# RMS norm with token-partition sums: a Newton reciprocal root on 128x4 values, spread by fp32 matmuls

## The edit

The squares become the stationary operand, in pieces of 128 tokens, and one column of ones the moving one, so that the sums of 512 tokens come out as 128x4 values with the tokens on the partitions. The reciprocal root of these is taken on DVE: an integer start value and three Newton steps. Then one fp32 matmul for each 128 tokens, with the column broadcast as stationary operand and the identity as moving one, spreads the values over all partitions into PSUM, where the multiplications read them. The root on ACT and the reciprocal over 128x512 are gone.

```diff
--- before.py
+++ after.py
@@ -528,22 +528,47 @@
         def gain(gi, kc):
             return sp[:, SP_G + gi * 8 + kc:SP_G + gi * 8 + kc + 1]
 
+        def tsx(out, in0, s1, s2, op0, op1, r, w):
+            S.op("dve", lambda e: e.tensor_scalar(out=out, in0=in0, scalar1=s1, scalar2=s2, op0=op0, op1=op1), r, w)
+
+        nst = rtmp[:, 0:80].rearrange("p (a b) -> p a b", a=2)
+        nstb = [Buf("nst0"), Buf("nst1")]
+        ncnt = [0]
+        I32 = mybir.dt.int32
+
+        def rsq(v, y, t, bufs):
+            ts(t.bitcast(I32), v.bitcast(I32), 1, None, ALU.logical_shift_right, ALU.bypass, bufs, bufs)
+            ts(y.bitcast(I32), t.bitcast(I32), -1, 0x5f3759df, ALU.mult, ALU.add, bufs, bufs)
+            for _ in range(3):
+                tt(t, y, y, ALU.mult, bufs, bufs)
+                tt(t, t, v, ALU.mult, bufs, bufs)
+                ts(t, t, -0.5, 1.5, ALU.mult, ALU.add, bufs, bufs)
+                tt(y, y, t, ALU.mult, bufs, bufs)
+
         def rmsnorm(cx, gi, to_x=False):
             NT = cx.NT
-            bk, bb, _ = pb()
+            nch = NT // 128
+            ni = ncnt[0] % 2
+            ncnt[0] += 1
+            n_ = nst[:, ni, :]
+            nb = [nstb[ni]]
+            bk, bb, bi = pb(hold=True)
             for kc in range(KC):
                 s = kc % 2
                 act(sq[:, s, :NT], cx.xT[:, kc, :NT], AF.Square, [cx.xb[kc]], [sqb[s]])
-                mm(bk[:, :NT], ones_bf, sq[:, s, :NT], kc == 0, kc == KC - 1, [sqb[s], cbb], [bb])
-            act(rtmp[:, :NT], bk[:, :NT], AF.Sqrt, [bb], [rtmpb], bias=EPS, scale=1.0 / D)
-            recip(rstd[:, :NT], rtmp[:, :NT], [rtmpb], [rstdb])
+                for c in range(nch):
+                    mm(bk[:, c:c + 1], sq[:, s, c * 128:(c + 1) * 128], ones_bf[:, 0:1], kc == 0 and c == 0, kc == KC - 1 and c == nch - 1, [sqb[s], cbb], [bb])
+            release(bi)
+            ts(n_[:, 0:nch], bk[:, 0:nch], 1.0 / D, EPS, ALU.mult, ALU.add, [bb], nb)
+            rsq(n_[:, 0:nch], n_[:, 8:8 + nch], n_[:, 16:16 + nch], nb)
+            b2, bb2, _ = pb()
+            for c in range(nch):
+                mm(b2[:, c * 128:(c + 1) * 128], n_[:, 8 + c:9 + c].broadcast_to([128, 128]), ident_f, c == 0, c == nch - 1, nb + [cfb], [bb2])
             for kc in range(KC):
-                if to_x:
-                    stt(cx.xT[:, kc, :NT], cx.xT[:, kc, :NT], gain(gi, kc), rstd[:, :NT], ALU.mult, ALU.mult,
-                        [cx.xb[kc], rstdb, spb], [cx.xb[kc]])
-                else:
-                    stt(cx.hT[:, kc, :NT], cx.xT[:, kc, :NT], gain(gi, kc), rstd[:, :NT], ALU.mult, ALU.mult,
-                        [cx.xb[kc], rstdb, spb], [cx.hb[kc]])
+                dst = cx.xT if to_x else cx.hT
+                db = cx.xb if to_x else cx.hb
+                stt(dst[:, kc, :NT], cx.xT[:, kc, :NT], gain(gi, kc), b2[:, :NT], ALU.mult, ALU.mult,
+                        [cx.xb[kc], bb2, spb], [db[kc]])
 
         def ffn(cxs, l):
             A.reset()
```

## What the kernel has to compute

```python
def rms_norm(x, g):
    xf = x.astype(jnp.float32)
    y = xf * lax.rsqrt(jnp.mean(xf * xf, axis=-1, keepdims=True) + RMS_EPS)
    return (y * g.astype(jnp.float32)).astype(x.dtype)
...
    for layer in range(DEPTH):
        hp = rms_norm(xp, norm_mix[layer])
        hs = rms_norm(xs, norm_mix[layer])
        ...
        xp = xp + yp
        xs = xs + ys
        xp = xp + swiglu(rms_norm(xp, norm_ffn[layer]), ffn_w1[layer], ffn_w3[layer], ffn_w2[layer])
        xs = xs + swiglu(rms_norm(xs, norm_ffn[layer]), ffn_w1[layer], ffn_w3[layer], ffn_w2[layer])
    y_prompt = rms_norm(xp, norm_final)
    y_sample = rms_norm(xs, norm_final)
```

## Baseline

| | before |
|---|---|
| time, median of 3 | 2910.23 us (2909.92 to 2911.47) |
| profiled execution | 2914.73 us, span of the slowest core 2913.7 us |
| granted TensorE clock, mean by core | 0.859 to 0.867 |
| busy, slowest core | PE 2202.1 us (76%), DVE 1130.4 us (39%), ACT 896.0 us (31%) |
| chain that ended last | PE 59%, DVE 14%, DMA 12%, issue 8%, ACT 6% |
| reciprocals of the norms (`rstd`) | 25, 71.8 us busy; 2% of the chain |
| PE idle before the matmuls that read `hT` | 83.3 us, of which 67.8 us ended by the norms' multiplications on DVE |
| fp32 transposes 128x128 on PE | 19, mean 295 ns |

### Profiler output for the unedited kernel

One profiled execution on the slowest core, in us unless ns is written; L12 is line 12 of the kernel. 1 busy time (PEld: TensorE's weight loads), 2 busy tenths in 40 slices (PEclk: granted clock), 3 DMA queues, 4 the chain that ended last, 5 costly groups with the idle time before them and its releaser, 6 DMA issues.

```text
span 2913.7 us, 36426 instructions; the slowest of 8 cores (2879.8 to 2913.7 us)
## 1 busy us (share of the span) xinstructions
PE 2202.1 (76%) x11759; PEld 1034.8 (36%) x11759; DVE 1130.4 (39%) x2050; ACT 896.0 (31%) x1678; POOL 257.3 (9%) x311
## 2 busy tenths in 40 slices
PE   4768976987789868877798689786644599762697
PEld 1323433433334343333243434332211245342353
DVE  4542127135431172265312631645345331271422
ACT  2441134114521251145211521345233221343211
POOL 0000100110001100100011001000111201000010
PEclk9879988989979999998799999798755699895698
DMA  9657981797549827974489269544787978615274
GB/s 197 78 63 95 127 126 30 102 138 152 87 60 139 130 35 106 147 152 73 73 111 134 45 103 141 98 73 77 206 296 259 246 111 126 98 22 112 47 109 96
DMA packets 293096, 336.42 MB, mean 115 GB/s; under 512 B 7184, under 2 KB 257808, under 8 KB 292752
## 3 DMA queue, kind: packets, MB, share of 16 engines
q0 software_dynamic: 256944, 272.89, 60.2%
q1 hardware_dynamic: 35968, 61.20, 6.9%
HBM read 528.55 MB, written 46.79 MB: 197 GB/s over the span
## 4 chain that ended last, share of the span: by engine, by line
PE 59%; DVE 14%; DMA 12%; issue 8%; ACT 6%; DVEq 1%; SPq 1%; ACTq 0%; POOL 0%; POOLq 0%
PE pb L415 58%; DMA wr<-w 6%; DVE arena L433 4%; DVE arena L424 4%; DMA arena<-st_in 3%; ACT arena L421 3%; DVE rstd L433 2%; ACT sq L421 1%; ACT L421 1%; PE pb L418 1%; DMA xT<-xTp 1%; DVE arena L427 1%; DVE stat L594 1%; DMA wr<-wo 1%; DVE hT L427 1%
## 5 line engine op out<-in xcount | busy, mean ns | idle before, releaser
L415 PE MATMUL pb<-hT,wr 128*128 128x512 bf16 x3776 | 914.2, 400 | 83.3 <-DVE hT L427 67.8
L415 PEld LDWEIGHTS pb<-hT,wr 128*128 128x128 bf16 x3776 | 380.3, 101 | 595.9 <-issue 207.8
L415 PE MATMUL pb<-arena,wr 128*128 128x512 bf16 (+1 forms) x2720 | 535.3, 362 | 44.3 <-DMA wr<-w 20.4
L421 ACT ACTIVATE arena<-pb 128x512 bf16<-128x512 f32 (+3 forms) x584 | 320.0, 559 | 720.1 <-PE pb L415 630.1
L415 PEld LDWEIGHTS pb<-arena,wr 128*128 128x128 bf16 x2720 | 254.7, 102 | 321.1 <-issue 82.5
L415 PE MATMUL pb<-arena 128*128 128x128 bf16 (+2 forms) x576 | 147.5, 360 | 272.5 <-DVE arena L424 150.8
L424 DVE TENSOR_TENSOR arena<-arena,pb 128x512 bf16<-128x512 f32 x220 | 133.5, 607 | 528.5 <-PE pb L415 507.3
L436 POOL DMA_DIRECT2D wr<-w x144 | 125.0, 869 | 1352.9 <-PE pb L415 1344.5
L421 ACT ACTIVATE sq<-xT 128x512 bf16<-128x512 f32 x160 | 93.4, 624 | 484.2 <-PE pb L415 332.8
L415 PE MATMUL pb<-wr,hT 128*128 128x512 bf16 x1024 | 234.4, 389 | 0.0
L424 DVE TENSOR_TENSOR xT<-pb,xT 128x512 f32<-128x512 f32 x96 | 66.4, 691 | 416.3 <-PE pb L415 416.3
(11 more groups left out here) (79 smaller groups left out, 1628.9 us busy)
## 6 DMA issues: line engine op xcount, KB each, us to landing
wr<-w POOLq DMA_DIRECT2D x112, 1024.0 KB, 12.8
arena<-st_in SPq DMA_DIRECT2D x64, 512.0 KB, 7.5
srs<-arena POOLq DMA_DIRECT2D x64, 512.0 KB, 7.5
wr<-wo POOLq DMA_DIRECT2D x30, 1024.0 KB, 9.6
wr<-wqk POOLq DMA_DIRECT2D x16, 1024.0 KB, 14.0
wr<-wv POOLq DMA_DIRECT2D x16, 1024.0 KB, 10.9
wr<-wg POOLq DMA_DIRECT2D x16, 1024.0 KB, 10.8
wr<-w POOLq DMA_DIRECT2D x16, 768.0 KB, 14.9
```

Of the source, the lines that this page charges most:

```text
L415: S.op("pe", lambda e: e.matmul(out, lhsT, rhs, start=start, stop=stop), r, w)
L421: S.op("act", lambda e: e.activation(out=out, in_=in_, func=func, bias=bias, scale=scale), r, w)
```

## Timing with the edit

New time over old: 1.0151, so slower.

The change makes the kernel slower: 2954.42 us median against 2911.68 us, a ratio of 1.0151 with a 95% interval of 1.0140 to 1.0163, or 44 us.

The account below looks back on a forecast made before the run. Each norm was taken as a stall of TensorE, all on the path. Losses of 5 us at lone norms, 28 at three boundaries, and 5, 3, 5 and 4 in the last tile made about 50, some perhaps hidden: 2955 us, 2930 to 2980.

Parts of the forecast that it names:

- The 5 us charged to the lone norms: Norms that stand alone: 12 of them were to lose about 0.4 us each, 5 us.
- the terms for the last tile: Where norms of prompt and sample follow one another: losses of 5, 3 and 5 us, and 4 us at the end.
- a lone norm wins nothing: At a norm standing alone, 6.4 to 6.9 us from last sum to first matmul, against 6.43 us before.
- The price of a small operation: In the root on VectorE: dependent 128x4 operations start 0.26 us apart, mostly fixed cost; 15 take about 3.9 us.
- The strongest way to the other side: Operations of 0.1 us: lone norms gain 29 us, queueing costs about 20, time near 2900 us; chance of faster 0.07.
- The wait at two boundaries: Between tiles, next-tile matmuls wait behind norm 4's spread: about 17 us after norm 0's sums, not 8.2; 9 us lost each.
- in the last tile, too, the loss is all in TensorE's order: Last tile: spreads waiting for VectorE hold up TensorE's queue, costing 5, 3 and 5 us, and 4 us at the end.
- the third boundary: The third boundary between tiles: about 10 us lost to spreads waiting in TensorE's queue.
- The four fp32 matmuls of a spread: After the small operations in each norm: estimated at 1.2 to 1.7 us, from the 295 ns of an fp32 transpose.
- twelve prompt norms as standing alone between stages: Count of lone norms: 12, each losing about 0.4 us.

## Review

### Why the prediction was right, and where it was not

**The main cause.** The change makes the kernel 44 us slower (ratio 1.0151) because nine of its 25 norms come second in a queue or serve only 128 tokens. With the changed norm in those nine alone the kernel was 35.5 us slower (ratio 1.0122), with it in the other sixteen alone 9 us (1.0031). It has two parts, read from the traces of the slowest cores (in brackets as the mean of the eight). Two boundaries between tiles cost 20.0 us (17.2): the final norm's spreading matmuls stand in TensorE's queue ahead of the next tile's first matmuls and wait there for VectorE. Five places with a sample norm cost 21.1 us (26.4): there a chain of 15 small operations and a spread, 4.83 us, took the place of a 0.95 us reciprocal; with the sample norms alone computed as before the change the five cost 0.9 us (0.6).

**The time was right.** 2955 us were predicted, 2930 to 2980, slower with a chance of 0.88; 2954.42 us were measured. That it came within 1 us is partly luck. The terms add up to about 50 us, from which some 5 were taken for work that might hide, without saying where. The 5 us charged to the lone norms show only as +1.6 us in the mean of the eight cores and not at all on the slowest (-1.2), and the terms for the last tile were a little too large for the slowest core.

**That a lone norm wins nothing was right.** The prediction set 15 operations at 3.9 us and a spread at 1.2 to 1.7 us against a table load, a root and a reciprocal of 3.35 us, and expected 0.4 us of loss. From the end of the sums to the first matmul it forecast 6.4 to 6.9 us, and 7.4 were measured; but the sums, now with one column to move, ended 0.5 us sooner, which it had not counted, so two errors nearly cancel. The operations took 4.12 us, and the gap before the first matmul grew by 0.3 to 0.6 us at six of nine lone norms. At the other three, behind layer 0, it grew by 1.7 to 1.9 us, which the prediction had missed: it charged the table load to every norm before the change, and at these there was none. ScalarE in the timeline of the kernel before, at the first of them:

```profile
242.93 3.65 ACT L421 ACTIVATE sq<-xT 128x512 bf16<-128x512 f32 x6 [16.05 <-PE pb L415]
247.19 0.60 ACT L421 ACTIVATE rtmp<-pb 128x512 f32<-128x512 f32 x1 [0.62 <-PE pb L415]
```

The root follows the squares with no load between them: the last table load before it, at 192.2 us, was for the root of the norm inside layer 0, the same function. How much of these gaps reaches the end stays open: the stretches around the lone norms, each from the last matmul of one stage to the last of the next, sum to 1.2 us less than before in the trace of the changed kernel (1.6 us more as the mean of the eight cores), but single stretches differ by up to 3 us between traces.

**The price of a small operation was right.** The prediction took 0.26 us from two dependent operations on 128x1 values; those on 128x4 start 0.27 us apart and last 0.16 us. The strongest way to the other side, 0.1 us each and a time near 2900 us, fell with that (its gain of 2.4 us at a lone norm took the low end of the 6.4 to 6.9 us, while the loss of 0.4 us took the high end): one Newton step less (four operations) took 27.4 us off TensorE's waits, 0.27 us for each operation in each of 25 norms, and 21 us off the time. The Trainium skill, page "VectorE: DVE Perf Modes", section "The TRN2 errata — SBUF-src ops pay a fixed extra latency per instruction", says that VectorE pays a fixed cost for each instruction whatever its size, measured there as about 150 cycles at 0.96 GHz; that is 156 ns, an estimate from the page. The trace agrees: 0.16 us for four values in a partition and 0.15 us for one.

**The wait at two boundaries was right.** The prediction expected 9 us at each, because TensorE cannot go on to matmuls whose inputs are ready while a spread ahead of them waits. The gaps grew by 8.8 and 9.0 us. With nothing altered but the place of the spreads the two boundaries cost 7.2 us in place of 20.0, and the whole kernel, in which three sample spreads were moved as well, was 16 us faster than the changed one (ratio 1.0096 to the kernel before). Of the 3.6 us that are left at each, 1.7 stand in the gap, where norm 4's sums still wait for norm 0's spread, and 1.05 are the late spread itself. The Trainium skill, page "TensorE: Matmul & The Clock Gate", section "Architectural detail: the array is 16× 32×32, not 1× 128×128", describes TensorE's queue as one that pulls weight loads ahead of matmuls in flight, and tells of nothing else that passes. The trace agrees: chunks ready at 640.9 us were read from 651.3 us on.

**One step failed in part: that in the last tile, too, the loss is all in TensorE's order.** The prediction gave about 10 us for the third boundary, 5, 3 and 5 us for the norms of the last tile and 4 us for the end, 27 us, and put them all on spreads that hold up TensorE. The stretches of TensorE's work there, each from the last matmul of one stage to the last of the next, grew by 7.1, 5.0, 1.2, 6.3 and 1.5 us, 21.1 in all (26.4 as the mean of the eight cores), so the size was fair. The reason holds for a smaller part. With three of the sample spreads moved behind the prompt's first matmuls the five places still cost 20.1 us (20.5). At the norms before the two feed-forward blocks of the last tile the move took about 3 us off a delay of 7.4 and 6.1 us; the rest stayed, since VectorE delivered the sample's chunks no earlier (at the first of the two they begin 20.3 us after the last matmul of the stage before, 20.4 in the changed kernel and 15.7 before the change). At the third boundary the move put the sample's chunks behind other work of VectorE and gained nothing. With the sample norms computed as before the change the five places cost 0.9 us (0.6). What was lost there is mostly the length of VectorE's chain on 128 tokens: 4.83 us against 1.05 us between the prompt's multiplications and the sample's. For 512 tokens the reciprocal took 3.35 us and the chain was a fair exchange; for 128 tokens its 15 operations take as long, and the reciprocal only 0.95 us.

**One term was mis-sized.** The four fp32 matmuls of a spread were put at 1.2 to 1.7 us and took 2.05 us. The prediction also counted twelve prompt norms as standing alone between stages, where the trace shows nine, and the start.

### What to carry to other kernels

A chain of small dependent VectorE operations has a price by its count, here 0.26 to 0.27 us each, for one value in a partition as for four; compare it with the single wide instruction it replaces at every size that instruction is used with, not at the largest alone. A matmul that waits for another engine is a barrier for all TensorE work behind it, so a norm that nothing needs soon should have its second half emitted later; and where two such chains follow one another, look into the other engine's queue as well before expecting the wait to vanish.

### What the runs showed of the hardware that was not expected

The same spread of four fp32 matmuls took 2.05 us or 1.05 us by where it stood. In the run with the spreads moved, the busy time of each engine over two stretches, with TensorE's granted clock (PEclk) after the engines, then the DMA share and GB/s:

```profile
637.60:639.70 2.10, 2.08 (x16) 2.04 (x16) 0.00 (x0) 0.00 (x0) 0.00 (x0) 0.50 1.24 207
653.30:654.30 1.00, 1.00 (x10) 0.97 (x9) 1.00 (x2) 0.64 (x2) 0.28 (x1) 1.00 0.00 0
```

Behind the wait for the roots the granted clock was 0.50, which is 1.2 GHz; right behind 32 matmuls it was 1.00, 2.4 GHz. A spread at the end of a wait is paid at half the clock: the 1.2 to 1.7 us of the prediction lie between the two levels.
